# Straight code for layers and experts, and a redistributed start, norm, router and projection stage, in a two-layer trunk

## The diff under test

1. The layer loop, the conditional pieces and the loop over pairs of experts in the first pass become straight code on TensorE, ScalarE, VectorE and GpSimd; SyncE's layer loop too. A second pass, if needed, stays a loop.
2. The first conditioning tiles now hold half the depth and twice the columns; TensorE takes two of eight, VectorE six. Their sums go to a PSUM bank of their own. The small parameter rows are loaded from ScalarE's queue. The arithmetic of the rotary angles moves behind the conditioning sums.
3. GpSimd computes eight of layer 1's sixteen mixer tiles of conditioning during layer 0's channel mixer.
4. In layer 1's second norm ScalarE takes every other block. The router multiplies with the router weights as the stationary side, one accumulation for all tokens, and transposes the logits; its steps on VectorE are grouped.
5. Units of FILL change places; the rotary key is summed before it is copied to the heads.
6. The branch and output projections rotate over up to four PSUM banks.

```diff
-FILL = {0: ["sv", "uq01", "uk01", "dq"], 1: ["uq23", "dk", "uk23"], 2: ["aq", "rot01", "rot23"],
-        3: ["dv", "rotk", "uv"], 4: ["ak"]}
+FILL = {0: ["sv", "dq", "uq01", "uk01"], 1: ["uq23", "dk", "uk23"], 2: ["rot01", "aq", "rot23"],
+        3: ["rotk", "dv", "uv"], 4: ["ak"]}
...
-FIRST_PE = (1, 4, 6)
-FIRST_DVE = tuple(i for i in range(8) if i not in FIRST_PE)
+FIRST_GROUP = (0, 1, 0, 2, 1, 2, 3, 3)
+FIRST_HALF = (0, 0, 1, 0, 1, 1, 0, 1)
+FIRST_DVE, FIRST_PE = (0, 2, 3, 5, 6, 7), (1, 4)
...
+BANK = {}
+for _u in UNITS:
+    _ring = (0, 1)
+    if _u[:3] in ("wbC", "wbB"):
+        _ring = (0, 1, 3)
+    elif _u[:2] in ("wb", "wo"):
+        _ring = (0, 1, 2, 3)
+    _n = len(BANK)
+    BANK[_u] = _ring[_n % len(_ring)] if _u[:2] in ("wb", "wo") else len([u for u in BANK if u[:2] not in ("wb", "wo")]) % 2
...
-            with pe.Fori(0, L) as l:
+            for l in range(L):
...
+                def first_tile(i):
+
+                    pe.wait_ge(first_full[i], 16)
+                    w, n, h = first_at(i), FIRST_GROUP[i], FIRST_HALF[i]
+                    for j in range(4):
+                        for k in range(4):
+                            ins = mm(ps[3][:, 4 * n + j:4 * n + j + 1], w[:, k, j * 128:(j + 1) * 128],
+                                     cond[:, 4 * h + k:4 * h + k + 1], start=i == 1 and j == 0 and k == 0,
+                                     stop=h == 1 and k == 3, skip_group_check=True)
...
                 for t in range(TB):
-                    mm(ps[4 + t][:, 0:8], htmp[:, k, t * 128:(t + 1) * 128], router_w[:, k, :],
-                       start=k == 0, stop=False)
...
+                ins = mm(ps[4][0:EXPERTS, 0:SEQ], router_w[:, k, :], htmp[:, k, :], start=k == 0, stop=k == KB - 1)
+            ins.then_inc(logits_full, 1)
...
-            npass = pe.value_load(npass_i[0:1, 0:1], min_val=1, max_val=2)
-            with pe.Fori(0, npass) as p:
+            def expert_pass(p):
...
-                with pe.Fori(0, PAIRS) as pair:
+                def one_pair(pair):
...
+                if p == 0:
+                    for pair in range(PAIRS):
+                        one_pair(pair)
+                else:
+                    with pe.Fori(0, PAIRS) as pair:
+                        one_pair(pair)
                 scatter(p * PAIRS + PAIRS - 1, 0)
+
+            expert_pass(0)
+            pe.wait_ge(npass_ready, 1)
+            npass = pe.value_load(npass_i[0:1, 0:1], min_val=1, max_val=2)
+            with pe.If(npass > 1):
+                expert_pass(1)
...
-                        TT(mkT[R, :, :], krr[R, :].unsqueeze(1).broadcast_to([32, HEADS, SEQ]),
-                           tmpA[R, 0:256].unsqueeze(1).broadcast_to([32, HEADS, SEQ]), ALU.add).then_inc(k_roped, 1)
+                        step(TT(krr[R, :], krr[R, :], tmpA[R, 0:256], ALU.add))
+                        dve.tensor_copy(mkT[R, :, :], krr[R, :].unsqueeze(1).broadcast_to([32, HEADS, SEQ])) \
+                            .then_inc(k_roped, 1)
...
+                    for i in EARLY:
+                        if i == EARLY[5]:
+                            pool.wait_ge(h_split, 12)
+                        for half in range(2):
+                            sum_ada(i, half, ada_early[:, i - EARLY[0], :], 1)
+                            if ada_place(i, half) + 2 < 2 * len(EARLY):
+                                load_ada(ada_place(i, half) + 2, 1, 1)
```

More of the change, by code:

```diff
@@ L113 @@
 LAST_ADA = 23
+EARLY = tuple(range(8, 16))
 def chunks_of(unit):
@@ L255, in trunk @@
         acc_full = sem("acc_full")
-        acc_free = [sem(f"acc_free{i}") for i in range(2)]
+        acc_free = [sem(f"acc_free{i}") for i in range(4)]
         sc_full = sem("sc_full")
@@ L337, in bank_of @@
         def bank_of(unit):
-            i = UNITS.index(unit)
-            return i % 2, i // 2, n_of(len(UNITS), 2, i % 2)
+            same = [u for u in UNITS if BANK[u] == BANK[unit]]
+            return BANK[unit], same.index(unit), len(same)
         def wait_acc_free(eng, unit, l):
@@ L352, in wait_all_drained @@
         def wait_all_drained(eng, units, l):
-            for bank in range(2):
+            for bank in range(4):
                 mine = [u for u in units if bank_of(u)[0] == bank]
@@ L598, in load_pair, with load_rows, row, when @@
                 sp.dma_start(dst, src).then_inc(e_raw[r], 16)
+        def load_rows(eng, l):
+            def row(name, n, src):
+                eng.dma_start(rows[ROW[name]:ROW[name] + n, 0:src.shape[1]], src).then_inc(rows_loaded, 16)
+            row("c", 8, a["c"].rearrange("b (n p) -> (b n) p", p=P))
+            row("norm1", 8, a["norm1_g"][l].rearrange("(n p) -> n p", p=P))
+            row("ada_b", 48, a["ada_b"][l].rearrange("(n p) -> n p", p=P))
+            row("norm2", 8, a["norm2_g"][l].rearrange("(n p) -> n p", p=P))
+            row("qn", 2, a["mla_q_norm_g"][l].rearrange("(n p) -> n p", p=P))
+            row("kvn", 1, a["mla_kv_norm_g"][l].rearrange("(n p) -> n p", p=P))
+            row("final", 8, a["final_norm_g"].rearrange("(n p) -> n p", p=P))
+            row("lq1", 1, a["diff_lq1"][l].rearrange("(n p) -> n p", n=1))
+            row("lk1", 1, a["diff_lk1"][l].rearrange("(n p) -> n p", n=1))
+            row("lq2", 1, a["diff_lq2"][l].rearrange("(n p) -> n p", n=1))
+            row("lk2", 1, a["diff_lk2"][l].rearrange("(n p) -> n p", n=1))
+            row("one_minus_lam", 2, a["lam_rows"][l])
+            for half in range(2):
+                r = ROW["diff"]
+                eng.dma_start(rows[r:r + 1, 64 * half:64 * half + 64],
+                             a["diff_norm_g"][l].rearrange("(n p) -> n p", n=1)).then_inc(rows_loaded, 16)
+        def when(eng, holds):
+            def run(work):
+                if isinstance(holds, bool):
+                    if holds:
+                        work()
+                else:
+                    with eng.If(holds):
+                        work()
+            return run
         block = ctx.enter_context(nc.Block())
@@ L608, in _ @@
                          a["positions"].broadcast_to([32, SEQ])).then_inc(start_loaded, 16)
-            sp.wait_ge(rows_cleared, 1)
-            with sp.Fori(0, L) as l:
-                with sp.If(l > 0):
+            for l in range(L):
+                if l > 0:
                     sp.wait_ge(params_ready, 1)
[L615 to L634, removed]
+                    load_rows(sp, l)
+                if l < 1:
                     for i in range(8):
@@ L652, in _ @@
                     load_chunk(sp, c, l)
-                with sp.If(l < 1):
+                if l < 1:
                     for c in FFN_CHUNKS:
@@ L877, in unit @@
                         b, q = name[2], int(name[4])
+                        bank, earlier, _ = bank_of(name)
+                        if bank >= 2 and earlier == 0:
+                            wait_sc_drained(pe, {2: "A2", 3: "A1"}[bank], l)
                         acc = wait_acc_free(pe, name, l)
@@ L1014, in values @@
                     ins.then_inc(values_done, 1)
-                for name in PRE:
+                unit("params")
+                unit("stats1")
+                if l < 1:
+                    first_tile(1)
+                    first_tile(4)
+                    first_sums(0)
+                    first_sums(2)
+                    first_sums(3).then_inc(shift_summed, 1)
+                else:
+                    pe.wait_ge(ada_summed, ADA_HALVES)
+                    for n in range(16):
+                        ins = mm(ps[3][:, n:n + 1], ada_first[:, n // 2, (n % 2) * 128:(n % 2) * 128 + 128],
+                                 C["ones"][:, 0:1], start=True, stop=True)
+                    ins.then_inc(shift_summed, 1)
+                unit("lam")
+                for name in PRE[PRE.index("iq"):]:
                     if name[0] == "@":
@@ L1033, in _ @@
                         stats(ps[YB], 1, int(name[2]) - 1)
-                with pe.If(l < 1):
+                if l < 1:
                     for g in range(FG + 1):
@@ L1146, in turn_weights @@
                     ins.then_inc(selw_turned, 1)
-                with pe.If(p > 0):
+                if p > 0:
                     pe.wait_ge(sel_ready, p + 1)
@@ L1450, in _ @@
                 high_of_h(0)
-                for name in PRE[PRE.index("ada_a") + 1:]:
+                for name in PRE[PRE.index("iq"):]:
                     if name[0] == "@":
@@ L1486, in _ @@
                 std("stats2")
-                with act.If(l < 1):
+                if l > 0:
+                    for i in range(4):
+                        m = 2 * i + 1
+                        act.wait_ge(x_scaled, i + 1)
+                        A(htmp[:, m, :], htmp[:, m, :], ACT.Identity, bias=adav[:, 24 + m:25 + m],
+                          scale=hscale[:, m:m + 1]).then_inc(h_odd, 1)
+                if l < 1:
                     high_of_h(1)
@@ L1629, in _ @@
                     keep_output(FEW)
+                if p == 0:
```

(79 more changed lines are left out.)

317 lines of the change are left out of this document (179 added, 138 removed).

## The program it belongs to

```python
def reference(x, c, positions, ada_w, ...):
    cond = jax.nn.silu(c)
    for l in range(DEPTH):                                   # DEPTH = 2
        mod = (cond @ ada_w[l] + ada_b[l])[:, None, :]       # 1024 x 6144 weights a layer
        sh1, sc1, g1, sh2, sc2, g2 = jnp.split(mod, 6, axis=-1)
        h = _rmsnorm(x, norm1_g[l]) * (1.0 + sc1) + sh1
        x = x + g1 * _hybrid_mixer(h, positions, w_in[l], ...)
        h = _rmsnorm(x, norm2_g[l]) * (1.0 + sc2) + sh2
        if l % 2 == 0:
            f = _swiglu(h, ffn_w1[l // 2], ffn_w3[l // 2], ffn_w2[l // 2])   # width 2816
        else:
            f = _moe(h, router_w[l // 2], router_b[l // 2], ...)  # top 2 of 8 experts, width 3584
        x = x + g2 * f
    return _rmsnorm(x, final_norm_g)

def _hybrid_mixer(h, ...):
    (aq, ..., gates) = _split_cols(h @ w_in)    # four attention branches ya, yb, yc, yd from these
    g = jax.nn.sigmoid(gates.astype(f32)).astype(h.dtype).reshape(b, s, N_BRANCHES, D_MODEL)
    merged = jnp.zeros_like(h)
    for n, y in enumerate((ya, yb, yc, yd)):
        merged = merged + g[:, :, n] * (y.reshape(b, s, BRANCH_WIDTH) @ w_branch[n])
    return merged @ w_out
```

## The kernel as it stood

| | |
|---|---|
| median of 3 runs | 1889.48 us (1886.63 to 1891.58) |
| profiled execution, its own time | 1888.13 us |
| its span | 1886.4 us |
| TensorE busy | 1757.6 us, 93% |
| VectorE busy | 1530.7 us, 81% |
| ScalarE busy | 1149.3 us, 61% |
| GpSimd busy | 502.4 us, 27% |
| moved by the DMA engines | 517.29 MB, mean 274 GB/s |
| mean granted TensorE clock | 0.957 of full speed |

### One profiled run, no edit

The page is one execution under the profiler, slowest core; times in us unless marked ns, Lnnn a source line. Parts: engine busy times, 40 slices in busy tenths (PEclk is TensorE's granted clock), DMA queues, the critical chain, the costliest instruction groups (busy, mean ns, idle before and its releaser), DMA issues.

```text
span 1886.4 us, 28894 instructions
## 1 busy us (share of the span) xinstructions
PE 1757.6 (93%) x10380; PEld 1532.4 (81%) x10380; DVE 1530.7 (81%) x1310; ACT 1149.3 (61%) x1153; POOL 502.4 (27%) x367
## 2 busy tenths in 40 slices
PE   7998999989997979998699999999999999999997
PEld 6978898889997879988687777877778877788775
DVE  6686885698845898857589997899879999889995
ACT  3363444344443644434378887788877888778874
POOL 0784880268703886822000000000000000000000
PEclk7798999989998989999799999999989999999998
DMA  9564463558745545542399999899999999999992
GB/s 319 161 196 139 161 209 122 170 167 269 255 155 165 190 158 181 184 161 91 111 393 397 398 397 382 333 397 398 397 354 346 397 397 397 374 343 397 397 397 115
DMA packets 256495, 517.29 MB, mean 274 GB/s; under 512 B 16004, under 2 KB 111054, under 8 KB 241998
## 3 DMA queue, kind: packets, MB, share of 16 engines
q1 hardware_dynamic: 244814, 473.22, 69.1%
q0 software_dynamic: 11520, 41.95, 6.3%
HBM read 514.09 MB, written 1.05 MB: 273 GB/s over the span
## 4 chain that ended last, share of the span: by engine, by line
PE 70%; DVE 12%; DMA 8%; issue 6%; ACT 3%; SPq 1%; DVEq 0%; ACTq 0%
PE ps L696 50%; DVE elo L2029 6%; DMA raw_more<-in_moe_w 6%; PE ps L688 3%; PE ps L689 3%; PE ps L953 2%; PE ps L1135 1%; DMA raw<-in_moe_w 1%; PE ps L982 1%; PE ps L766 1%; PE ps L756 1%; PE ps L1116 1%; PE ps L1108 1%; PE ps L786 1%; PE ps L1012 1%
## 5 line engine op out<-in xcount | busy, mean ns | idle before, releaser
L394 DVE TENSOR_TENSOR slo<-raw,shi 128x1024 fp32r<-128x1024 f32 (+2 forms) x210 | 378.6, 1842 | 85.6 <-ACT shi L385 84.5
L2029 DVE TENSOR_TENSOR elo<-raw_more,ehi 128x2048 fp32r<-128x2048 f32 x192 | 432.5, 2284 | 4.2 <-ACT ehi L1525 3.3
L1525 ACT CAST ehi<-raw_more 128x2048 fp32r<-128x2048 f32 x192 | 365.6, 1914 | 63.0 <-DMA raw_more<-in_moe_w 41.4
L696 PE MATMUL ps<-hh,shi 128*128 128x256 f32 x1280 | 371.0, 290 | 16.3 <-DVE hl L1701 15.7
L696 PE MATMUL ps<-hh,slo 128*128 128x256 f32 x1280 | 363.3, 284 | 0.0
L696 PE MATMUL ps<-hl,shi 128*128 128x256 f32 x1280 | 363.3, 284 | 0.0
L2029 DVE TENSOR_TENSOR elo<-raw,ehi 128x2048 fp32r<-128x2048 f32 x144 | 325.0, 2285 | 13.3 <-issue 5.9
L1525 ACT CAST ehi<-raw 128x2048 fp32r<-128x2048 f32 x144 | 273.4, 1908 | 57.0 <-DMA raw<-in_moe_w 30.4
L385 ACT CAST shi<-raw 128x1024 fp32r<-128x1024 f32 (+2 forms) x210 | 208.9, 1032 | 113.8 <-PE ps L696 98.2
L696 PEld LDWEIGHTS ps<-hh,shi 128*128 128x128 f32 x1280 | 247.8, 194 | 25.4 <-issue 22.1
L696 PEld LDWEIGHTS ps<-hl,shi 128*128 128x128 f32 x1280 | 248.1, 194 | 0.3
(11 more groups left out here) (327 smaller groups left out, 3073.8 us busy)
## 6 DMA issues: line engine op xcount, KB each, us to landing
raw_more<-in_moe_w SPq DMA_DIRECT2D x192, 1024.0 KB, 12.3
raw<-in_moe_w SPq DMA_DIRECT2D x144, 1024.0 KB, 12.4
raw<-in_w_in SPq DMA_DIRECT2D x50, 1024.0 KB, 5.2
ada_raw<-in_ada_w POOLq DMA_DIRECT2D x80, 512.0 KB, 4.2
raw<-in_ffn_w SPq DMA_DIRECT2D x33, 1024.0 KB, 5.3
raw<-in_w_branch SPq DMA_DIRECT2D x8, 1024.0 KB, 5.5
raw<-in_w_out SPq DMA_DIRECT2D x8, 1024.0 KB, 5.5
raw<-in_ada_w SPq DMA_DIRECT2D x4, 1024.0 KB, 10.3
```

Source lines behind the costliest of these rows:

```text
L394: dve.tensor_tensor(slo[:, u, 0:n], raw[:, slot, half * n:(half + 1) * n], shi[:, u, 0:n].bitcast(f32), ALU.subtract).then_inc(split_full[ ...
L696: ins = mm(outp, lhs, rhs, start=first and n == 0, stop=last and n == 2, skip_group_check=True)
L1525: act.copy(ehi[:, j % EHI, :], raw_at(j % ERAW)).then_inc(e_hi, 1)
L2029: TT(elo[:, j % ELO, :], raw_at(j % ERAW), ehi[:, j % EHI, :].bitcast(f32), ALU.subtract) \
```

## Measured

New time over old: 0.9838, so faster.

The changed kernel takes 1855.02 us (median of 4 runs, 1845.30 to 1866.19) where the kernel before takes 1888.06 us (1882.78 to 1891.58). The ratio is 0.9838, with a 95% interval of 0.9801 to 0.9875. The profiled execution took 1853.13 us, its span is 1851.3 us.

A forecast was written before the change was run, and what follows sets the result against it. The prediction took TensorE to bound the kernel nearly everywhere, with only its gaps to win; 5 + 8 + 9 + 5 + 1 + 7 + 3 = 38 us took 1889.5 to about 1851 us, between 1828 and 1876.

The forecast's parts named there:

- TensorE bounds nearly everywhere, so only its gaps can be won: Whole kernel: TensorE is the bound nearly everywhere, almost no matmul is removed, so only its idle gaps can be shortened.
- Straight code in the experts: Experts: straight code returns 3 us, since the weights' transfers at 375 GB/s bind as closely as TensorE.
- Four banks: Projections of both layers: of 11.6 us waiting for a bank's reader, four banks should return 9 us.
- The rotary key: Rotary key wait, 14.3 us of TensorE's time: the new order and cheaper copy should return 8 us.
- The start: Start of the kernel: two half tiles on TensorE, then VectorE's sums and the tiles' arrival end last; 5 us saved.
- The router: Router stretch, where TensorE idles 15.4 of 50 us at a clock of 0.76: shorter chains should return 7 us.
- GpSimd's moved sums: Layer 1's mixer: taking GpSimd's work out of it was left at 1 us.
- The layer boundary and other branches: Layer boundary loses its branches, and about half of the 10.5 us of issue goes: 5 us together.
- The strongest way to be slower: Ahead of the experts: clock falls 0.05 over 950 us, some 50 us lost, about 1901 us; slower by over 0.3%: 0.07.

## Review

### Why the prediction was right in its sum and wrong in its terms

The main cause of the measured outcome is the straight code, in the experts above all. The stage from the smaller expert's first product to the end takes 926.9 us before and 915.4 after; with the loop over the pairs put back alone it takes 930.7 us, and the kernel 1871.3 us instead of 1855 to 1859. In seven traces of kernels with straight code this stage takes 913.5 to 916.4 us. Made alone on the kernel before, the straight code of layers and pairs brings 1891.3 to 1874.0 us, 17 of some 33 us (9 to 21 by the interval). The router stage gives 8 more, the start 3.5; these two are read from the traces, and no run undid them alone.

The prediction was 1851 us, between 1828 and 1876, and 1855.0 was measured. It came near because its errors cancelled, 17 us of gains that were not there against experts that gave four to five times their 3 us and terms that came out about right; that is luck.

- **TensorE bounds nearly everywhere, so only its gaps can be won.** Right in direction, but time was also won in busy stretches. TensorE's busy time fell by 21.6 us, 7 of them at the start where its conditioning matmuls are fewer, and most of the rest because the granted clock rose from 0.957 to 0.966 in the mean. Among the experts the kernel with the loop has 6 us more of idle TensorE and 9.4 us more of matmul time at the lower clock; some 5 of the 9.4 us lie ahead of the first boundary's stops and may not be the loop's.
- **Straight code in the experts: 3 us predicted, 11.5 measured between the traces and 15 with the loop put back.** This is the term that was mis-sized most. It was argued from the average of a long stretch, in which the DMA engines were 99% busy at 375 GB/s, that transfers bind as closely as TensorE. The average hid three boundaries between pairs. At the first one with the loop ScalarE stood still for 3.9 us, VectorE for 3.1 and TensorE's weight loads for 2.3, without any operation to wait for, and TensorE's matmuls stood for 1.8 us there and for 2.6 us at each of the other two. In the 60 us around the first one the transfers ran at 302 GB/s, and at 358 in the changed kernel, where the clock stays at 1.00 there and the longest such stop is 1.6 us, of TensorE's weight loads. The transfers do not hide the boundary, since they wait for VectorE themselves: in the kernel before, SyncE's issues of expert weights waited 635.9 us in all for VectorE to finish a low part and so free a raw buffer.

```profile
SPq L598 <- DVE elo L2029: 635.9, 309, 9.6
```

- **Four banks: 9 us predicted, none found.** With the projections back on two banks the kernel took 1853.7 us, and the projection stages 61.2 us each instead of 62.0 and 61.8. The prediction took the 11.6 us that TensorE waited for a bank's reader as time to be won. With four banks that row falls to 2.7 us, and waits for the low part of the merged branches (7.5 us, hardly any before) come in its place: a wait for VectorE that is taken away early is met again at the next of its results.
- **The rotary key: 8 us predicted, none found.** The wait went from 14.3 us to nothing, and with the old order and the old key put back a wait of 7.3 us returned while the kernel took 1849.8 us. With both this and the banks undone it took 1855.5 us against 1859.3 for the changed kernel beside it, where the two terms together said 17 us. The attention and projection stages of both layers took 537.3 us in sum with both undone, and 538.6 and 536.1 us in two traces of the changed kernel. That the two gave nothing at all is not shown to the microsecond, as single runs of one kernel lie up to 21 us apart; a loss of 17 us is excluded. Both kernels with the old order took 45 us instead of 50 in the stage ahead of layer 0's attention, at a granted clock of 0.96; the new order may cost this, and the cause is open.
- **The start: 5 us predicted, 3.5 measured.** The reason held: the tiles' arrival and VectorE's sums end last now, not TensorE's 96 matmuls. VectorE's rotary arithmetic now stands behind its sums in that chain and takes some of the gain, 3.4 us from 38.8 to 42.2 us. The straight code alone shortened the start by 1.1 us.
- **The router: 7 us predicted, 8.2 measured** (51.2 to 43.0 us). Up to the larger expert's first product, where the router's work ends, the chain became 8.9 us shorter (32.3 to 23.4). The straight code alone left it at 31.8 us, so the gain is put down to the shorter chains; no run undid them alone, and which of them gave how much was not separated.
- **GpSimd's moved sums: 1 us predicted, about nothing found.** That small term hides two large ones. The attention of layer 1 gained 8 to 11 us (5 to 11 over the six traces with the early sums): VectorE's low parts took 1.59 us on average instead of 1.92 with all the sums in it, and part of the gain is a granted clock of 0.983 instead of 0.951 in the best trace. The channel mixer of layer 0 and the stage behind layer 1's first norm lost 13 us between them in one comparison (6.7 and 6.2), and 8 to 13 us over all traces; at the end of that mixer the same low part takes 1.98 us with GpSimd at work and 1.22 without. With the sums moved back the kernel took 1852.2 us, 7 us less than the changed kernel beside it, a difference that the intervals (0.9764 to 0.9857 and 0.9813 to 0.9888 of the kernel before) do not settle.
- **The layer boundary and other branches: 5 us predicted.** This term had its price from the wrong place. It took half of a row of 10.5 us in which TensorE waited for nothing the profile shows; 4.15 us of that row stood ahead of the experts' first product and 6.4 us among the experts, which the experts' term was to cover. The layer boundary itself had a gap of 2.75 us, and the straight code takes it away: no such gap is in the traces with straight code. The attention of layer 0 became 5.2 us shorter, and 3.9 with the straight code alone, but there it is the clock (0.937 before, 0.952 with it). The channel mixer stage was 3.7 us shorter with the straight code alone; the changed kernel has 203.5 us there where 199.2 stood before, with GpSimd's moved sums in it.
- **The strongest way to be slower,** a clock that falls as gaps are filled, did the reverse: with fewer gaps the clock fell less often, 0.966 in the mean against 0.957.

The Trainium skill, in "Advanced Engine Details and Errata", section "Control Flow Timing", puts a compare-and-branch at about 108 ns. The stops of 2.3 to 4.4 us at the boundaries of the loop are more than twenty times that, so the branch itself does not account for them. The section "ISA Cache" of the Trainium skill's same page gives the instruction cache as 32 KB (128 KB on TensorE) with only two lines of 256 instructions. Where a turn of the loop is longer than the cache, each jump back would mean a new fetch. The instruction queues fit that: 128 packets in the changed kernel, 156 with nothing but the loop over the pairs put back, and 161 before. That the engines stood waiting for these packets is not shown.

The Trainium skill, in "SBUF — State Buffer", section "SBUF: two separate sides", says that a VectorE operation with two SBUF inputs and a GpSimd operation that reads SBUF lock each other out of a shared port pair. The low parts are such operations, and the traces agree: in the same 50 us they took 1.98 us each with GpSimd busy for 44.74 us, and 1.22 us with GpSimd idle.

### What to carry to other kernels

A row of waits is not a gain: ask which result of the slower engine the same stage needs next, and count only what shortens the last of them. Look for boundaries of loops inside a stage whose average looks full: there several engines stood idle for 2 to 4 us each without a releaser, one after the other, and fewer transfers ran around them; a stretch at the lower clock followed at some of them. Before a row of waits is priced, see at which times its waits lie. Work moved off one stage onto an engine that shares with VectorE must be priced where it lands as well as where it leaves.

### What the runs showed of the hardware

- A jump back in the loop over the pairs (about 990 matmuls, 130 ScalarE and 125 VectorE operations a turn) left ScalarE idle for 3.86 us, VectorE for 3.09 and TensorE's weight loads for 2.25, with nothing to wait for. Each engine stopped at its own time, ScalarE 4.5 us before TensorE. Weight loads alone also stand for up to 1.9 us at other places of the changed kernel's experts.
- The time of one and the same kernel goes with the granted clock: four runs of the changed kernel had spans of 1864.4, 1855.1, 1851.3 and 1843.5 us at mean clocks of 0.956, 0.962, 0.966 and 0.969.
- The gap at the first boundary is followed by matmuls of 0.63 us where those just before it took 0.39. The lower clock is not tied to such a gap: from 1145 to 1155 us, ahead of it, the clock was already at 0.53, with TensorE fully busy in that window and 7.8 of 10 us in the one before; and at the second boundary a gap of 2.62 us was followed by no fall.
- The same VectorE subtraction of 128x1024 float32 took 1.22 us with GpSimd idle and 1.98 us on average with GpSimd busy for 44.74 of 50 us.
